# A streaming-encoder layer on eight cores: high parts of two x tiles on VectorE, opening of both operands in four transfers

## The chip, the cores and the metric

The kernel runs on 8 cores of one Trainium2 chip, as one program with different inputs for each core. A time is device microseconds of the slowest core. TensorE multiplies, ScalarE and VectorE prepare operands and read results, GpSimd (POOL) does small row work, and SyncE (SP) issues all DMAs in order on one queue.

## What is computed

One layer: x goes through a token mixer, cross-attention into 256 memory tokens, and a SwiGLU network, each between two RMS norms. Cut to what the change touches:

```python
xn = rmsnorm(x, norm_mix_pre)
h = xn @ w_in                       # q, k, v, g, a, u, sv side by side
loga = log_sigmoid(a @ w_gate_up + b_gate) / 16
cum = cumsum(loga within a chunk of 64)
k_dec = k * exp(cum_end - cum)
u_c = einsum('chk,chv->hkv', k_dec, v)          # per chunk
state = exp(cum_end) * state + u_c              # over all chunks so far
o = q @ state                                    # read at the chunk's end
```

The sequence has 1024 positions of width 1024. The state at a position depends on all positions ahead of it.

## The kernel before

**Tiling.** Core c owns 128 positions. For the recurrence it also needs the k and a columns of every tile ahead of it, so each core goes over its own tile and seven others (`NPRE = 7`; those that don't exist are zero). The seven tiles are called x slabs 0 to 6. Each comes in two forms: transposed columns (`x_tiles[j, 0]`, issued at L396) for the product with `w_ka`, the 272 columns of k and a, and rows (`x_tiles[j, 1]`, L406) for the sum of squares and for the outer product.

**Two-part operands.** TensorE gets each fp32 operand as a high and a low part (fp32r). The high part is a ScalarE copy from `raw` to `high` (L580), the low part is raw minus high by VectorE (L887), written over the raw tile. A product is then three matmuls (L1181 to L1183): high by high, low by high, high by low.

**The opening.** SP issues, in this order (L408 to L429): first half of the core's own x transposed (`actT_raw`, L410), the gain columns (`cols`, 20 KB, L413), first half of `w_ka` (L414), second halves of both, x slab 0 (L396), the own rows (`res`, L417), x slab 1, the gate weights, `rows(0)`, then in turn a slab and the rows of the one before it, with mem and memT in between. ScalarE makes `actT_hi` (L678) and `wka_hi` (L683) per half, VectorE the low parts (L991, L995). GpSimd makes constants first; ten matmuls on them (L1358) keep TensorE at work until the first product.

**The steps.** A loop over i runs on each engine; in step i TensorE does `keys(i)`, 24 matmuls with tile i - 1 (i = 0: the own tile). Between the two halves of `keys(i)` stand the small matmuls of earlier tiles: `gate(i - 2)` (L1234), `suffix(i - 3)` (L1248, L1257), and behind the second half `turn_gate(i - 1)` (L1222), the turning of the a columns. From step 4 on, the outer product of an earlier tile is added.
- ScalarE in step i: exponential and logarithm of the gate (L627, L631), the next high part (L580), `read_ka(i)` (L619, L621), then for some tiles the square of the next rows (L564) with logarithm and exponential of its sum. Ahead of the loop stand slab 0, the square of res, slab 1, `read_ka(0)`, the gate weights and the square of `rows(0)`. The square of tile n + 1's rows uses `rows(n)`.
- `decays(0)` (L637, L640) follows the square of the third rows; TensorE's `turn_gate(2)` waits for it (L1221).
- VectorE: `columns_lo(s)` (low part of slab s), `gate_lo(i)` (L915, for which `turn_gate(i)` waits), `gate_rows` (L924), `gate` (zm, za: L933, L934, for which ScalarE's exponential waits).

TensorE, ScalarE and VectorE each run their own instruction list in order, and meet in semaphores. `slab_landed` and `rows_landed` count DMAs, `xT_hi_ready` and `xT_lo_ready` the parts of the tiles. `high` has five buffers (`NH = 5`), `raw` seven, so no x slab waits for a buffer.

```python
for h in range(2):                                   # ScalarE, L675
    act.wait_ge(ownT_landed[h], 16)
    nc.scalar.activation(actT_hi[:, ks, :], actT_raw[:, ks, :], ACT.Copy)
    act.wait_ge(wka_landed[h], 16)
    for k in range(h * KT // 2, (h + 1) * KT // 2):
        nc.scalar.activation(wka_hi[:, k, :], wka_raw[:, k, :], ACT.Copy, scale=col["mix"][:, k:k + 1])
split_to(0); square_tile(0); rstd_log(0); rstd_exp(0); split_to(1); read_ka(0)
```

Of the kernel before, what the change touches and what calls it, by code (L numbers as in the profile page):

```python
# [45 lines left out]

ORDER = [("x", 7), ("q", 1), ("v", 2), ("sv", 2), ("u", 2), ("g", 2), ("K0", 2), ("wo", 4), ("K1", 2),
# [35 lines left out]
def build(nc, x_tiles, x_own, x_own_t, mem, mem_t, w_ka, columns, weights, w_ffn_c, w_gate, sg_ln_g, sg_ln_b,  # L83
# [14 lines left out]
    SQUARED_AHEAD = (1, 2, 3, TILES - 1)  # L98
    assert D == 1024 and MT == 2

    ctx = ExitStack()
    with ctx:
# [26 lines left out]
        early = region(KT * KA * 4 * 2 + 2 * KT * KW * 4)  # L129
        wka_raw = place("wka_raw", [P, KT, KA], F32, early)  # L130
        wka_lo = place("wka_lo", [P, KT, KA], F32R, early)
        wka_hi = place("wka_hi", [P, KT, KA], F32R, early + KT * KA * 4)
        kxT_hi = place("kxT_hi", [P, KT, KW], F32R, early + KT * KA * 8)
        kxT_lo = place("kxT_lo", [P, KT, KW], F32R, early + KT * KA * 8 + KT * KW * 4)
# [10 lines left out]
        actT_at = region(4 * K)  # L145
        actT_raw = place("actT_raw", [P, KT, P], F32, actT_at)
        actT_lo = place("actT_lo", [P, KT, P], F32R, actT_at)
# [67 lines left out]
        VECTORS = [("mem", KT), ("mix", KT), ("x", KT), ("ffn", KT), ("onorm", HEADS), ("bsp", HEADS)]  # L215
        cols = sbuf("cols", [P, sum(w for _, w in VECTORS)])
# [55 lines left out]
        cols_landed, own_landed = sem("cols_landed"), sem("own_landed")  # L272
        ownT_landed = [sem(f"ownT_landed{h}") for h in range(2)]
        wka_landed = [sem(f"wka_landed{h}") for h in range(2)]
# [5 lines left out]
        own_hi_ready, own_lo_ready = sem("own_hi_ready"), sem("own_lo_ready")  # L280
        squared, log_ready, rstd_ready = sem("squared"), sem("log_ready"), sem("rstd_ready")
# [31 lines left out]


        def hi_of(s):
            return high[:, s % NH, :]
# [65 lines left out]
        def _(sp):  # L382
# [161 lines left out]
        def _(act):  # L544
# [130 lines left out]
            for h in range(2):  # L675
                ks = slice(h * KT // 2, (h + 1) * KT // 2)
                act.wait_ge(ownT_landed[h], 16)
                nc.scalar.activation(actT_hi[:, ks, :], actT_raw[:, ks, :], ACT.Copy).then_inc(own_hi_ready, 1)  # L678
                if h == 0:
                    act.wait_ge(cols_landed, 16)  # L680
                act.wait_ge(wka_landed[h], 16)
                for k in range(h * KT // 2, (h + 1) * KT // 2):
                    nc.scalar.activation(wka_hi[:, k, :], wka_raw[:, k, :], ACT.Copy,  # L683
                                         scale=col["mix"][:, k:k + 1]).then_inc(wka_hi_ready, 1)

            split_to(0)
            square_tile(0)
            rstd_log(0)
            rstd_exp(0)
# [901 lines left out]
```

## Time and profile before

| | us |
|---|---|
| median of 2 runs | 310.25 (310.2 to 310.3) |
| profiled execution | 310.22 |
| its span, slowest core (6) | 308.5 |
| spans of the eight cores | 307.0 to 308.5 |
| TensorE matmul busy | 292.6 (95%) |
| VectorE busy | 239.8 (78%) |
| ScalarE busy | 227.1 (74%) |
| GpSimd busy | 22.6 (7%) |

The span runs from the first to the last instruction of a core. Busy times are sums over the whole span; the stages differ, and the change lies in the first 30 us. A busy TensorE isn't one at its peak, since the ends of pipelined matmuls are modelled. Core 6 is meant wherever no core is named.

### The profile page before, as it was taken

To read this page: it belongs to the slowest core of one execution; us is meant where nothing else is said; L and a number is where in the kernel's file an instruction comes from. 1 tells how busy PE (TensorE), PEld (TensorE's weight loads), DVE (VectorE), ACT (ScalarE), POOL (GpSimd) and SP (SyncE) were. 2 spreads that over 40 slices of the span, in tenths; PEclk is the share of its full clock that TensorE was granted. 3 is DMA by queue.
4 is the path that set the end of the run, shared out by engine and by line. 5 is a ranking of instruction groups with operands and counts; after the bars stand their busy time and mean duration, and the time that the engine had idled before them with its cause. 6 is when DMAs were issued, how large, how long until landed. Compare 5 with 4: busy or idle time off the path is not lost.

```text
span 308.5 us, 4368 instructions; the slowest of 8 cores (307.0 to 308.5 us)
## 1 busy us (share of the span) xinstructions
PE 292.6 (95%) x1630; PEld 256.2 (83%) x1630; DVE 239.8 (78%) x323; ACT 227.1 (74%) x361; POOL 22.6 (7%) x50
## 2 busy tenths in 40 slices
PE   5789999999999999999999999999999999999991
PEld 5678899889987898998888898688888889888881
DVE  0656877999969998869968757699898688988503
ACT  2799999988789977499647556798886488866200
POOL 3001224320002100110000000200000000000001
PEclk9999999999999999999999999998888888888887
DMA  7999965435989999997994989999999899990001
GB/s 174 300 350 331 329 231 187 169 127 179 258 262 308 343 314 314 341 322 245 292 344 129 286 312 296 328 331 344 293 316 333 275 290 321 343 354 23 2 0 68
DMA packets 13974, 79.94 MB, mean 259 GB/s; under 512 B 1664, under 2 KB 2048, under 8 KB 6656
## 3 DMA queue, kind: packets, MB, share of 16 engines
q1 hardware_dynamic: 13952, 79.65, 79.5%
q8 instruction: 13, 0.21, 0.3%
q14 instruction: 9, 0.07, 0.1%
HBM read 79.12 MB, written 0.52 MB: 258 GB/s over the span
## 4 chain that ended last, share of the span: by engine, by line
PE 70%; DVE 7%; ACT 4%; issue 2%; POOL 0%; POOLq 0%; DVEq 0%; ACTq 0%
PE ps L1181 22%; PE ps L1183 22%; PE ps L1182 22%; DVE low L889 3%; PE ps L1344 3%; ACT high L582 1%; DVE low L887 1%; DVE memT_lo L962 1%; DVE res L984 1%; ACT junk L660 0%; ACT L776 0%; ACT sq_junk L564 0%; DVE mix L1080 0%; DVE kd_lo L969 0%; DVE za L934 0%
## 5 line engine op out<-in xcount | busy, mean ns | idle before, releaser
L889 DVE SCALAR_TENSOR_TENSOR low<-raw,cols,high 128x512 fp32r<-128x512 f32 (+3 forms) x80 | 71.8, 957 | 8.9 <-ACT high L582 8.9
L1181 PE MATMUL ps<-high,actT_hi 128*128 128x512 f32 (+1 forms) x184 | 73.4, 399 | 0.2 <-DVE low L889 0.2
L1182 PE MATMUL ps<-high,actT_lo 128*128 128x512 f32 (+1 forms) x184 | 72.5, 394 | 0.0
L887 DVE TENSOR_TENSOR low<-raw,high 128x1024 fp32r<-128x1024 f32 x56 | 66.6, 1227 | 6.3 <-ACT high L580 6.2
L582 ACT ACTIVATE high<-raw,cols 128x512 fp32r<-128x512 f32 (+3 forms) x80 | 65.3, 884 | 8.0 <-PE ps L1183 6.3
L580 ACT ACTIVATE high<-raw 128x1024 fp32r<-128x1024 f32 x56 | 56.4, 1052 | 9.7 <-DMA raw<-in_weights 6.7
L1183 PE MATMUL ps<-low,actT_hi 128*128 128x512 f32 (+1 forms) x144 | 56.4, 392 | 0.0
L1181 PEld LDWEIGHTS ps<-high,actT_hi 128*128 128x128 f32 x184 | 37.2, 202 | 7.3 <-issue 0.6
L1182 PEld LDWEIGHTS ps<-high,actT_lo 128*128 128x128 f32 x184 | 37.1, 202 | 6.1
L1183 PEld LDWEIGHTS ps<-low,actT_hi 128*128 128x128 f32 x144 | 28.7, 199 | 5.3
L889 DVE SCALAR_TENSOR_TENSOR low_extra<-raw_extra,cols,high 128x1024 fp32r<-128x1024 f32 (+1 forms) x20 | 22.5, 1174 | 1.9 <-ACT high L582 1.8
L582 ACT ACTIVATE high<-raw_extra,cols 128x1024 fp32r<-128x1024 f32 (+1 forms) x20 | 20.1, 1057 | 3.0 <-PE ps L1183 3.0
L1181 PE MATMUL ps<-high,hT_hi 128*128 128x512 f32 x44 | 19.2, 436 | 0.0
L1182 PE MATMUL ps<-high,hT_lo 128*128 128x512 f32 x44 | 19.1, 433 | 0.0
L1181 PE MATMUL ps<-memT_hi,high 128*128 128x256 f32 x64 | 18.4, 287 | 0.2 <-DVE low L887 0.2
L1181 PE MATMUL ps<-wka_hi,high 128*128 128x272 f32 x56 | 17.0, 303 | 1.6 <-DVE low L887 1.6
L1183 PE MATMUL ps<-memT_lo,high 128*128 128x256 f32 x64 | 18.1, 283 | 0.0
L1182 PE MATMUL ps<-memT_hi,low 128*128 128x256 f32 x64 | 18.1, 283 | 0.0
L1181 PE MATMUL ps<-kd_hi,high 128*128 128x256 f32 x56 | 17.4, 311 | 0.6 <-DVE kd_lo L969 0.5
L1183 PE MATMUL ps<-wka_lo,high 128*128 128x272 f32 x56 | 16.2, 289 | 0.0
L1182 PE MATMUL ps<-wka_hi,low 128*128 128x272 f32 x56 | 16.1, 288 | 0.0
L1183 PE MATMUL ps<-low_extra,actT_hi 128*128 128x512 f32 (+1 forms) x40 | 16.0, 399 | 0.0
(209 smaller groups left out, 575.0 us busy)
## 6 DMA issues: line engine op xcount, KB each, us to landing
raw<-in_weights SPq DMA_DIRECT2D x46, 1024.0 KB, 10.5
raw_extra<-in_weights SPq DMA_DIRECT2D x10, 1024.0 KB, 9.9
raw<-in_x_tiles SPq DMA_DIRECT2D x14, 512.0 KB, 17.9
raw_extra<-in_w_ffn_c SPq DMA_DIRECT2D x4, 768.0 KB, 8.6
raw<-in_w_ffn_c SPq DMA_DIRECT2D x4, 768.0 KB, 9.9
wka_raw<-in_w_ka SPq DMA_DIRECT2D x2, 544.0 KB, 7.4
mem_raw<-in_mem SPq DMA_DIRECT2D x1, 1024.0 KB, 20.8
memT_raw<-in_mem_t SPq DMA_DIRECT2D x1, 1024.0 KB, 21.3
```

Of the source, the lines that this page charges most:

```text
L580: ins = nc.scalar.activation(hi_of(s)[:, cs], raw_of(s)[:, cs], ACT.Copy)
L582: ins = nc.scalar.activation(hi_of(s)[:, cs], raw_of(s)[:, cs], ACT.Copy, scale=g)
L887: ins = nc.vector.tensor_tensor(lo_of(s)[:, cs], raw_of(s)[:, cs], hi, ALU.subtract)
L889: ins = nc.vector.scalar_tensor_tensor(out=lo_of(s)[:, cs], in0=raw_of(s)[:, cs], scalar=g, in1=hi, op0=ALU.mult, op1=ALU.subtract)
L962: nc.vector.scalar_tensor_tensor(out=memT_lo[:, k, :], in0=memT_raw[:, k, :], scalar=col["mem"][:, k:k + 1], in1=memT_hi[:, k, :].bitcast( ...
L984: nc.vector.scalar_tensor_tensor(out=res[:, qs], in0=ybuf[:, qs], scalar=rstd_y[:, n:n + 1], in1=res[:, qs], op0=ALU.mult, op1=ALU.add).th ...
L1181: nc.tensor.matmul(dst, fh, mh, start=first, stop=False, skip_group_check=True)
L1182: nc.tensor.matmul(dst, fl, mh, start=False, stop=False, skip_group_check=True)
L1183: return nc.tensor.matmul(dst, fh, ml, start=False, stop=last, skip_group_check=True)
L1344: ins = nc.tensor.transpose(ps[:, TBANK[name][part], k * P:(k + 1) * P], src[:, (first + k) * P:(first + k + 1) * P], ident[:, :])
```

## The change

- **Opening.** The own x (transposed) and `w_ka` come in four transfers (pieces) of both operands: piece n holds columns 2n and 2n + 1 of both, 800 fp32 a partition, in one contiguous block of a new input `opening`. The 40 gain columns stand ahead of piece 0. All land in one buffer `open_raw`; ScalarE and VectorE work piece by piece, and `keys(0)` waits for pieces. The low parts get buffers of their own instead of overwriting the raw ones.
- **First x tile in halves.** Slab 0 is two DMAs of 256 KB, two high parts and two low parts of 512 columns; `keys(1)` waits for the first half ahead of its first matmuls and for the second ahead of the other half.
- **Slabs 1 and 2** (`DVE_TILES`). VectorE waits for the DMA, copies raw to `high` and then makes the low part. ScalarE leaves both out. The waits on `xT_hi_ready` count only ScalarE's tiles.
- **Order.** On ScalarE `read_ka(0)` stands where slab 1 stood. On VectorE `columns_lo(1)` comes ahead of `gate_lo(0)`.
- **Warming.** Six matmuls on constants instead of ten.

```diff
+VECTORS = [("mem", 8), ("mix", 8), ("x", 8), ("ffn", 8), ("onorm", HEADS), ("bsp", HEADS)]
+NCOLS = sum(w for _, w in VECTORS)
+PIECES = 4
+PIECE = 2 * (P + KA)
+    DVE_TILES = (1, 2)
...
+        def tiles_of_act(s):
+            return sum(t not in DVE_TILES for t in range(s + 1))
+        def open_x(n):
+            o = NCOLS + n * PIECE
+            return open_raw[:, o:o + 2 * P].rearrange("p (k m) -> p k m", m=P)
...
-            for h in range(2):
-                ks = slice(h * KT // 2, (h + 1) * KT // 2)
-                sp.dma_start(actT_raw[:, ks, :], x_own_t[h].rearrange("p (k n) -> p k n", n=P)).then_inc(
-                    ownT_landed[h], 16)
-                if h == 0:
-                    sp.dma_start(cols[:, :], columns).then_inc(cols_landed, 16)
-                sp.dma_start(wka_raw[:, ks, :], w_ka[h].rearrange("p (k n) -> p k n", n=KA)).then_inc(
-                    wka_landed[h], 16)
-            slab(0)
+            first = NCOLS + PIECE
+            sp.dma_start(open_raw[:, 0:first], opening[0:P * first].rearrange("(p n) -> p n", n=first)).then_inc(
+                open_landed[0], 16)
+            for n in range(1, PIECES):
+                a = NCOLS + n * PIECE
+                o = P * a
+                sp.dma_start(open_raw[:, a:a + PIECE], opening[o:o + P * PIECE].rearrange("(p n) -> p n", n=PIECE)).then_inc(
+                    open_landed[n], 16)
+            sp.dma_start(raw_of(0)[:, 0:D // 2], x_tiles[0, 0, :, 0:D // 2]).then_inc(first_landed, 16)
+            sp.dma_start(raw_of(0)[:, D // 2:D], x_tiles[0, 0, :, D // 2:D]).then_inc(slab_landed[0], 16)
             sp.dma_start(res[:, :], x_own).then_inc(own_landed, 16)
...
-                    split(next_slab[0])
+                    if next_slab[0] not in DVE_TILES:
+                        split(next_slab[0])
...
+            for n in range(PIECES):
+                act.wait_ge(open_landed[n], 16)
+                nc.scalar.activation(actT_hi[:, 2 * n:2 * n + 2, :], open_x(n), ACT.Copy).then_inc(own_hi_ready, 1)
+                for k in range(2 * n, 2 * n + 2):
+                    nc.scalar.activation(wka_hi[:, k, :], open_wka(k), ACT.Copy,
                                          scale=col["mix"][:, k:k + 1]).then_inc(wka_hi_ready, 1)
-            split_to(0)
+            act.wait_ge(first_landed, 16)
+            nc.scalar.activation(hi_of(0)[:, 0:D // 2], raw_of(0)[:, 0:D // 2], ACT.Copy).then_inc(first_hi, 1)
+            act.wait_ge(slab_landed[0], 16)
+            nc.scalar.activation(hi_of(0)[:, D // 2:D], raw_of(0)[:, D // 2:D], ACT.Copy).then_inc(xT_hi_ready, 1)
+            next_slab[0] = 1
             square_tile(0)
             rstd_log(0)
             rstd_exp(0)
+            read_ka(0)
             split_to(1)
-            read_ka(0)
...
             def columns_lo(s):
-                split_half(s, 0, xT_hi_ready, s + 1, xT_lo_ready)
+                if s in DVE_TILES:
+                    dve.wait_ge(slab_landed[RAW_SLOT[s]], 16)
+                    nc.vector.tensor_copy(hi_of(s)[:, 0:D], raw_of(s)[:, 0:D]).then_inc(dve_hi_ready, 1)
+                    split_half(s, 0, dve_hi_ready, DVE_TILES.index(s) + 1, xT_lo_ready)
+                else:
+                    split_half(s, 0, xT_hi_ready, tiles_of_act(s), xT_lo_ready)
...
-            columns_lo(0)
+            dve.wait_ge(first_hi, 1)
+            nc.vector.tensor_tensor(lo_of(0)[:, 0:D // 2], raw_of(0)[:, 0:D // 2], hi_of(0)[:, 0:D // 2].bitcast(F32),
+                                    ALU.subtract).then_inc(first_lo, 1)
+            dve.wait_ge(xT_hi_ready, 1)
+            nc.vector.tensor_tensor(lo_of(0)[:, D // 2:D], raw_of(0)[:, D // 2:D], hi_of(0)[:, D // 2:D].bitcast(F32),
+                                    ALU.subtract).then_inc(xT_lo_ready, 1)
+            columns_lo(1)
             gate_lo(0)
-            columns_lo(1)
...
+                if i == 1:
+                    pe.wait_ge(*((first_lo, 1) if ks[0] == 0 else (xT_lo_ready, 1)))
                 if ks[0] == 0:
-                    if i:
+                    if i > 1:
                         pe.wait_ge(xT_lo_ready, i)
...
-            for _ in range(10):
+            for _ in range(6):
```

## Rows read from the trace of the kernel before

**Rows 1.** The page's first line: span, instructions, and range over the cores.
```profile
span 308.5 us, 4368 instructions; the slowest of 8 cores (307.0 to 308.5 us)
```

**Rows 2.** Busy time of each engine by stretch; count, clock, DMA share, GB/s; core 6.
```profile
core 6: us, PE busy (x) PEld busy (x) DVE busy (x) ACT busy (x) POOL busy (x), PEclk, DMA share, GB/s
40.00:50.00 10.00, 10.00 (x82) 9.89 (x81) 8.05 (x15) 9.79 (x22) 4.12 (x5) 1.00 0.65 230
```

**Rows 3.** Waits of TensorE, 14 to 72 us: total, times, longest.
```profile
PE ps L1181 <- DVE low L887: 1.6, 2, 0.9
PE ps L1222 <- ACT decay L640: 0.6, 1, 0.6
```

**Rows 4.** Spans and mean granted clock of two cores.
```profile
core 3: 307.2 us, clock 0.935
...
core 6: 308.5 us, clock 0.935
```

**Rows 5.** Timeline of ScalarE, core 3: start, duration, engine, line, operation.
```profile
26.26 0.16 ACT L640 ACTIVATE decay<-ps 128x4 f32<-128x4 f32 x1
```

**Rows 6.** Timeline of ScalarE, core 6; in brackets idle time before, and its releaser.
```profile
11.06 1.76 ACT L683 ACTIVATE wka_hi<-wka_raw,cols 128x272 fp32r<-128x272 f32 x4 [0.63 <-DMA wka_raw<-in_w_ka]
12.83 1.06 ACT L580 ACTIVATE high<-raw 128x1024 fp32r<-128x1024 f32 x1
...
18.32 1.06 ACT L564 ACTIVATE sq_junk<-raw 128x1024 f32<-128x1024 f32 x1 [0.26 <-DMA raw<-in_x_tiles]
...
19.94 1.04 ACT L580 ACTIVATE high<-raw 128x1024 fp32r<-128x1024 f32 x1
20.89 0.27 ACT L619 ACTIVATE a_rows<-ps,rstd 128x32 fp32r<-128x32 f32 x1
...
21.41 1.06 ACT L564 ACTIVATE sq_junk<-raw 128x1024 f32<-128x1024 f32 x1
...
25.99 1.06 ACT L564 ACTIVATE sq_junk<-raw 128x1024 f32<-128x1024 f32 x1 [0.58 <-DMA raw<-in_x_tiles]
...
27.88 0.17 ACT L640 ACTIVATE decay<-ps 128x4 f32<-128x4 f32 x1
```

**Rows 7.** Timelines of ScalarE: core 1 (first row), core 5 (the other two).
```profile
25.55 1.06 ACT L564 ACTIVATE sq_junk<-raw 128x1024 f32<-128x1024 f32 x1 [1.22 <-DMA raw<-in_x_tiles]
...
16.16 1.06 ACT L580 ACTIVATE high<-raw 128x1024 fp32r<-128x1024 f32 x1 [0.67 <-DMA raw<-in_x_tiles]
...
21.37 1.06 ACT L564 ACTIVATE sq_junk<-raw 128x1024 f32<-128x1024 f32 x1 [0.22 <-DMA raw<-in_x_tiles]
```

**Rows 8.** Busy time by stretch, columns as in rows 2; core 6.
```profile
0.00:5.00 5.00, 1.22 (x5) 1.22 (x6) 0.57 (x1) 1.91 (x2) 2.72 (x21) 1.00 0.59 128
...
20.00:25.00 5.00, 4.46 (x36) 4.24 (x35) 2.84 (x6) 4.91 (x13) 0.00 (x0) 1.00 1.01 364
```

**Rows 9.** Timeline of VectorE, core 6.
```profile
21.01 1.22 DVE L887 TENSOR_TENSOR low<-raw,high 128x1024 fp32r<-128x1024 f32 x1 [1.02 <-ACT high L580]
...
22.61 0.42 DVE L934 SCALAR_TENSOR_TENSOR za<-zm,ps 128x256 f32<-128x256 f32 x1
```

**Rows 10.** Timeline of TensorE, core 6.
```profile
15.21 0.39 PE L1181 MATMUL ps<-wka_hi,high 128*128 128x272 f32 x1 [0.89 <-DVE low L887]
...
19.28 0.39 PE L1181 MATMUL ps<-wka_hi,high 128*128 128x272 f32 x1 [0.68 <-DVE low L887]
...
23.23 0.33 PE L1222 MATMUL ps<-ident,a_rows 128*128 128x128 f32 x1 [0.54 <-DVE a_rows L915]
...
28.19 0.30 PE L1222 MATMUL ps<-ident,a_rows 128*128 128x128 f32 x1 [0.61 <-ACT decay L640]
```

**Rows 11.** Groups of VectorE by shape: busy us, mean ns, idle before; core 6.
```profile
L1136 DVE TENSOR_SCALAR probs<-probs,den 128x256 f32<-128x256 f32 x4 | 1.1, 350 | 0.0
...
L1070 DVE TENSOR_SCALAR sv_sb<-sv_sb,mv,rstd_ln 128x512 f32<-128x512 f32 x1 | 0.5, 540 | 0.0
```

**Rows 12.** Timeline of TensorE, core 6, two matmuls in a row.
```profile
10.17 0.43 PE L1181 MATMUL ps<-wka_hi,actT_hi 128*128 128x272 f32 x1
10.40 0.43 PE L1182 MATMUL ps<-wka_hi,actT_lo 128*128 128x272 f32 x1
```

More of the change, by code:

```diff
@@ L80, in width, with build @@
     return 2 * HC if SLABS[s][0] == "C" else SW
-def build(nc, x_tiles, x_own, x_own_t, mem, mem_t, w_ka, columns, weights, w_ffn_c, w_gate, sg_ln_g, sg_ln_b,
+def build(nc, x_tiles, x_own, opening, mem, mem_t, weights, w_ffn_c, w_gate, sg_ln_g, sg_ln_b,
           w_spatial, norm_mix_post, norm_x_post, norm_ffn_post, out):
@@ L985, in post_norm @@
                                                    in1=res[:, qs], op0=ALU.mult, op1=ALU.add).then_inc(x_ready, 1)
-            for h in range(2):
-                ks = slice(h * KT // 2, (h + 1) * KT // 2)
-                dve.wait_ge(own_hi_ready, h + 1)
-                nc.vector.tensor_tensor(actT_lo[:, ks, :], actT_raw[:, ks, :], actT_hi[:, ks, :].bitcast(F32),
+            for n in range(PIECES):
+                ks = slice(2 * n, 2 * n + 2)
+                dve.wait_ge(own_hi_ready, n + 1)
+                nc.vector.tensor_tensor(actT_lo[:, ks, :], open_x(n), actT_hi[:, ks, :].bitcast(F32),
                                         ALU.subtract).then_inc(own_lo_ready, 1)
-                for k in range(h * KT // 2, (h + 1) * KT // 2):
+                for k in range(2 * n, 2 * n + 2):
                     dve.wait_ge(wka_hi_ready, k + 1)
-                    nc.vector.scalar_tensor_tensor(out=wka_lo[:, k, :], in0=wka_raw[:, k, :],
+                    nc.vector.scalar_tensor_tensor(out=wka_lo[:, k, :], in0=open_wka(k),
                                                    scalar=col["mix"][:, k:k + 1], in1=wka_hi[:, k, :].bitcast(F32),
@@ L1558 @@
     shared = {
-        "mem": inputs["mem"][0], "mem_t": slabs(inputs["mem"][0].T, KT)[0], "w_ka": slabs(np.concatenate([k, a], axis=1), KT // 2), "columns": columns,
+        "mem": inputs["mem"][0], "mem_t": slabs(inputs["mem"][0].T, KT)[0],
         "weights": weights, "w_ffn_c": slabs(gate_up(2 * D, 2 * D + HC), 1), "w_gate": w_gate,
@@ L1568, in turned, with opening @@
         return tile.reshape(P, KT, P).transpose(2, 1, 0).reshape(P, D)
+    w_ka = np.concatenate([k, a], axis=1).reshape(KT, P, KA)
+    def opening(tile):
+        own = tile.reshape(P, KT, P).transpose(1, 2, 0)
+        pieces = [np.concatenate([own[2 * n], own[2 * n + 1], w_ka[2 * n], w_ka[2 * n + 1]], axis=1)
+                  for n in range(PIECES)]
+        pieces[0] = np.concatenate([columns, pieces[0]], axis=1)
+        return np.concatenate([piece.reshape(-1) for piece in pieces])
     tiles = x.reshape(CORES, P, D)
@@ L1578 @@
         maps.append(dict(shared, x_tiles=before, x_own=np.ascontiguousarray(tiles[c]),
-                         x_own_t=np.ascontiguousarray(
-                             turned(tiles[c]).reshape(P, 2, D // 2).transpose(1, 0, 2))))
+                         opening=opening(tiles[c])))
     nc = bacc.Bacc("TRN2", target_bir_lowering=False, num_devices=CORES)
-    names = ["x_tiles", "x_own", "x_own_t", "mem", "mem_t", "w_ka", "columns", "weights", "w_ffn_c", "w_gate",
+    names = ["x_tiles", "x_own", "opening", "mem", "mem_t", "weights", "w_ffn_c", "w_gate",
              "sg_ln_g", "sg_ln_b", "w_spatial", "norm_mix_post", "norm_x_post", "norm_ffn_post"]
```

42 lines of the change are left out of this document (18 added, 24 removed).

## The prediction

> **What bounds the kernel now.** I read the spans of all cores first, then the page, the busy time by stretch, the waits, and the timelines of ScalarE, VectorE and TensorE of the slowest core over the first 30 us, because every edit lies there. The profiled execution spans 308.5 us on core 6 [rows 1] and took 310.22 us, so 1.7 us lie outside the span; the median of the runs is 310.25 us. From 40 to 50 us TensorE is busy all the time, with 82 matmuls in 10 us or 0.12 us each, and ScalarE is busy for 9.79 of 10 us [rows 2]: two engines are full at once. TensorE's waits between 14 and 72 us are short: 1.6 us for low parts by VectorE and 0.6 us for the decay exponential of ScalarE [rows 3]. So what is won or lost before about 30 us should reach the end, unless a later wait takes it.
>
> One instruction shows where that is settled. ScalarE's decay exponential (L640) starts at 27.88 us on core 6 and at 26.26 us on core 3, and their spans are 308.5 and 307.2 us [rows 4 to 6]: 280.6 and 280.9 us behind that instruction on both. The 1.6 us between the cores at L640 comes out as 1.3 us at the end. The question is therefore how much earlier L640 starts.
>
> What comes before it on ScalarE is an in-order list: square of the rows of tile 0 (x rows of `rows(0)`) at 18.32, high part of the third x tile at 19.94, the two readouts from 20.89, square of the next rows at 21.41, square of the third rows at 25.99, L640 at 27.88 [rows 6]. Two of these squares waited for their DMA: 0.26 us at 18.32 and 0.58 us at 25.99. Core 1 waited 1.22 us for the third rows, and core 5 waited 0.22 us for the second [rows 7]. ScalarE's list and the DMA stream are thus nearly tied: the stream moves 364 GB/s at a full share by 20 to 25 us [rows 8], and all x tiles, rows and weights stand in one line on SP's queue.
>
> **The opening in four transfers.** Bytes, row count and number of transfers ahead of the second x tile stay the same: eight transfers with res and that tile before, eight after, and 1.66 MB of first operands either way. Each piece is a quarter, so the first matmul comes sooner, but the last piece cannot land before the second half of `w_ka` did, at 11.06 us [rows 6]. From there I count ScalarE: one 128x256 high part and two 128x272, at 1.76 / 4 = 0.44 us each [rows 6], end at 12.4; the first half of tile 0 is half of 1.06 us plus some start, 0.6, to 13.0; its low part by VectorE, half of 1.22 plus some start, 0.7 [rows 9], to 13.7. TensorE starts on tile 0 at about 13.7 instead of 15.21 [rows 10]: 1.5 us sooner. The second half is ready by 14.3, ahead of the first half's 12 matmuls, so halving costs nothing more. The `read_ka(0)` that is moved ahead of tile 1 waits for res, as before.
>
> **High parts of tiles 1 and 2 on VectorE.** ScalarE loses two activations of 1.04 to 1.06 us. Start to start one is 20.89 - 19.94 = 0.95 us [rows 6]. VectorE gains two 128x1024 copies. No such copy is in the trace; its nearest rows are two tensor_scalar with SBUF operands, 350 ns at 256 columns and 540 ns at 512 [rows 11]. The line through them gives 0.92 us at 1024. Its bounds are 0.54 us (half the width) and 1.22 us (the two-operand subtraction of the same width [rows 9]). I take 0.9 us. VectorE stood idle for 1.02 us before the low part at 21.01 [rows 9], waiting for just this high part, so the copy takes ScalarE's place in the chain and not other work's. The Trainium skill (VectorE: DVE Perf Modes, the perf-mode tier table) says that an fp32 tensor_copy within SBUF runs two elements a cycle and a tensor_tensor one; by it the copy would be near 0.7 us, and the sum below 0.2 us better on VectorE's side.
>
> Tile 1: it has landed by 16.16 us (core 5 waited for it until then [rows 7]). Copy to 17.1, low part to 18.2, and `gate_lo(0)`, now queued behind it with TensorE's `turn_gate(0)` behind that, to 18.4. The product with tile 1 then starts near 18.5, not 19.28 [rows 10]: 0.8 us sooner.
> Tile 2: rows(0) landed at 18.32; the tile is 0.5 MB behind, 1.45 us at 364 GB/s, so 19.8 us. Copy and low part end at about 21.9, against 21.01 + 1.22 = 22.2. zm and za follow, so za ends at 22.7 against 23.03 [rows 9], and `turn_gate(1)` starts at 22.9 against 23.23 [rows 10]. This is 0.3 us sooner, with a copy of 1.22 us no gain.
>
> **What reaches L640.** ScalarE cannot square rows(0) before 18.32, where it waited. Without the high part of tile 2 it is free for the second rows at 18.32 + (21.41 - 18.32) - 0.95 = 20.46. These rows are 1.05 MB behind rows(0), 2.9 us at 364 GB/s, so they land at 21.2: instead of 0.95 us, 0.2 us is left. Core 5, which waited there, wins nothing. The square of the third rows waited for its DMA until 25.99, and the bytes ahead of it are unchanged: on core 6 nothing is left, and L640 stays at 27.88. TensorE's `turn_gate(2)` at 28.19 waits for L640 [rows 10], so TensorE's 1.5, 0.8 and 0.3 us end in that wait, 0.6 us wide before. Cores that did not wait there keep 0.2 to 0.3 us. Sum, against the profiled execution: 310.22 - 1.5 (TensorE) + 1.5 (back in waits) - 0.2 (ScalarE, on the cores that keep it) = 310.0 us.
>
> **Six instead of ten warming matmuls.** They end before the first piece is converted, and TensorE works at half rate there in any case: matmuls of 272 columns start 0.23 us apart at 10.2 us, the 1.2 GHz level, against 0.12 us later [rows 12, 2]. I cost it at nothing, because the 1.5 us won on tile 0 cover it; without that cover it is a rival.
>
> **The rivals.**
> A. The gain passes. If the third rows land before ScalarE is ready, L640 moves by up to two removed activations, 1.9 us. VectorE's chain caps it at what za gives: 0.3 us with 0.9 us copies, 0.7 us with 0.54 us ones. For: most cores did not wait for the third rows. Against: core 6 and core 1 did, and the slowest core counts. Time 309.3 to 309.8.
> B. The stream itself is earlier. In the first 5 us it moves 128 GB/s at a share of 0.59 [rows 8]; the 20 KB column transfer with 160-byte rows is in there and goes away. If all landings come 0.5 to 1 us sooner, L640 does too: 309.2 to 309.7. Against: all but 20 KB is as large as before. The Trainium skill (DMA: Bandwidth & Descriptors, Specifications) asks for 512 bytes or more in a row for full rate; by it these 128 rows of 160 bytes are slow ones, and this would help B.
> C. Slower: VectorE is last. Its copies are near 1.22 us or more, so za is no earlier than 23.03, and a tile 2 that lands 0.5 us late now goes through copy, low part, zm and za before ScalarE's exponential. It decides from za later than 23.1 us, where ScalarE now takes it. A copy of 1.22 us brings za to 23.0, half a microsecond of a late tile to 23.5: 0.4 us, in full on a core without a DMA wait behind it, and as much again if both copies stretch; 310.3 to 310.8. The clock adds to the same place: if TensorE also runs tiles 0 and 1 at the 1.2 GHz level, each pass of 24 matmuls costs 24 x 0.11 = 2.6 us more; the first lies under the 1.5 us won, the second puts `turn_gate(1)` at about 25 us and L640 about 1.5 us later, 311.7. The Trainium skill (TensorE: Matmul & The Clock Gate, Part 1) makes the slow clock the default that activity lifts; fewer warming matmuls speak against the change by that rule.
> D. Nothing comes of it at all, because a DMA sets L640 on every slowest core: 310.2, inside my main case.
>
> **How the numbers follow.** Main case with D, 309.9 to 310.3: 0.5. A: 0.17. B: 0.15. C with long copies: 0.12; C with the slow clock: 0.04; anything else 0.02. The range 309.0 to 310.9 takes in A, B and the first form of C, and leaves out some 0.1. Faster or slower by over 2%, about what a measurement of this kernel can tell from no change, means 6.2 us. A whole sum of both removed activations and 1.5 us of opening is 3.4 us and doesn't reach it; slower by 6.2 us would need the slow clock over more than two passes. So 0.01 faster, 0.97 within 2%, 0.02 slower.
>
> **What would show it.** In the profile after: the first product with tile 0 near 13.7 and with tile 1 near 18.5; two copies of about 0.9 us on VectorE; squares that wait for DMA at 18.3, 21.2 and 25 to 26 us, with more idle time on ScalarE before them; L640 at 27.6 to 27.9 on the slowest core, and the span 280.6 to 280.9 us behind it. The prediction is wrong if L640 starts more than 0.6 us earlier (then the landings moved), if ScalarE waits for za rather than DMA (C), or if the distance from L640 to the end isn't kept.

## The result, and the profile after

The changed kernel takes 311.1 us in the median (310.58 to 312.64, 15 runs) beside 310.2 us of the kernel before (309.75 to 310.56, 13 runs): a ratio of 1.0041, 95% interval 1.0021 to 1.0061. That is 0.6 to 1.9 us slower. The prediction had 310.0 us, at most 310.9. In some executions the cores of one die run at a lower clock than the others; here and below, ratios leave such executions out and medians do not.

The profiled execution took 310.92 us. Two of its cores, 6 and 7, kept the full TensorE clock to the end and are left out of the comparison; the page is that of core 5. First the page's head, against [rows 1]:

```profile
span 309.2 us, 4357 instructions; the slowest of 8 cores (297.6 to 309.2 us)
...
PE 292.8 (95%) x1622; PEld 254.4 (82%) x1622; DVE 241.1 (78%) x328; ACT 225.4 (73%) x362; POOL 22.8 (7%) x50
```

Busy time by stretch, as in [rows 2] and [rows 8], core 5:

```profile
core 5: us, PE busy (x) PEld busy (x) DVE busy (x) ACT busy (x) POOL busy (x), PEclk, DMA share, GB/s
0.00:5.00 5.00, 1.22 (x5) 1.22 (x6) 0.11 (x1) 1.85 (x3) 2.72 (x21) 1.00 0.56 160
20.00:25.00 5.00, 3.47 (x26) 3.12 (x26) 3.56 (x9) 3.78 (x10) 0.00 (x0) 1.00 1.00 352
40.00:50.00 10.00, 10.00 (x82) 9.90 (x81) 7.41 (x13) 9.77 (x24) 3.73 (x5) 1.00 0.64 226
```

The same core in the kernel before:

```profile
0.00:5.00 5.00, 1.22 (x5) 1.22 (x6) 0.69 (x1) 1.91 (x2) 2.72 (x21) 1.00 0.65 164
20.00:25.00 5.00, 4.84 (x38) 4.60 (x37) 2.99 (x8) 4.68 (x12) 0.00 (x0) 1.00 0.99 347
```

On core 5 the first 5 us move 160 GB/s, beside 164 before. Over the eight cores it is 153 to 174 GB/s, where it was 105 to 164 (128 on core 6), so the start of the stream became faster on most cores. ScalarE is busy for 3.78 of 5 us at 20 to 25 us on core 5, where it was 4.68; the medians of the eight cores are 4.46 and 4.86. The stretch from 40 to 50 us is much as it was.

The timeline of ScalarE, core 5, stands against [rows 6] and [rows 7]; the last row is now L662:

```profile
17.47 1.06 ACT L585 ACTIVATE sq_junk<-raw 128x1024 f32<-128x1024 f32 x1 [1.38 <-DMA raw<-in_x_tiles]
...
21.12 1.06 ACT L585 ACTIVATE sq_junk<-raw 128x1024 f32<-128x1024 f32 x1 [1.19 <-DMA raw<-in_x_tiles]
...
24.97 1.06 ACT L585 ACTIVATE sq_junk<-raw 128x1024 f32<-128x1024 f32 x1
...
26.85 0.17 ACT L662 ACTIVATE decay<-ps 128x4 f32<-128x4 f32 x1
```

And that of VectorE, core 5, against [rows 9]:

```profile
15.13 0.69 DVE L1025 CAST high<-raw 128x1024 fp32r<-128x1024 f32 x1 [1.64 <-DMA raw<-in_x_tiles]
15.86 1.23 DVE L909 TENSOR_TENSOR low<-raw,high 128x1024 fp32r<-128x1024 f32 x1
...
19.34 0.69 DVE L1025 CAST high<-raw 128x1024 fp32r<-128x1024 f32 x1 [1.34 <-DMA raw<-in_x_tiles]
...
21.66 0.42 DVE L956 SCALAR_TENSOR_TENSOR za<-zm,ps 128x256 f32<-128x256 f32 x1
```

Of TensorE, core 5, against [rows 10], the first product with tile 0 and two waits:

```profile
12.95 0.39 PE L1213 MATMUL ps<-wka_hi,high 128*128 128x272 f32 x1
...
17.29 0.33 PE L1257 MATMUL ps<-ident,a_rows 128*128 128x128 f32 x1 [1.06 <-DVE a_rows L937]
...
22.28 0.33 PE L1257 MATMUL ps<-ident,a_rows 128*128 128x128 f32 x1 [1.53 <-DVE a_rows L937]
```

The second of these squares waits for its rows (1.19 us), and the third does not. So it is on all eight cores: 0.70 to 1.19 us of wait for the second rows, none for the third. Before, three cores waited for the second rows (0.09 to 0.57 us) and two for the third.

So the front of the kernel did get faster. The exponential that the prediction used as its gauge (L640, now L662) begins at 26.16 us in the median of the eight cores, and between 25.81 and 26.85; before it was 27.00, between 26.26 and 27.88. That is 0.84 us gained. But the end is later, so something behind the gauge cost more than it gained.

To find it, the stretches between ScalarE's landmarks were laid side by side. These are differences of start times in the timelines of ScalarE, the median over the cores that fell to 0.81 (eight before, six after): from the gauge to the exponential of step 3, on to the copy of `mem_row`, to the high part of `qT`, to the fourth `junk` square of the post-normalizations, and to the end of the span.

```
                     gauge   to e(3)  to mem_row  to qT_hi  to junk(4)   to end   gauge to end
before               27.00    15.89     59.82      51.96      34.16     118.95     280.8
after                26.21    16.19     59.83      52.39      34.77     119.33     282.5
difference           -0.79    +0.30     +0.01      +0.43      +0.61      +0.38      +1.7
```

The loss is in two kinds of place: 0.30 us between 26 and 42 us, and 1.4 us behind 103 us, in the long weight products.

The 0.30 us is visible in VectorE's timeline, core 5:

```profile
35.34 0.23 DVE L937 SCALAR_TENSOR_TENSOR a_rows<-ps,rstd,a_rows 128x16 fp32r<-128x16 f32 x1 [0.39 <-ACT k_sb L643]
35.78 1.23 DVE L909 TENSOR_TENSOR low<-raw,high 128x1024 fp32r<-128x1024 f32 x1 [0.20 <-issue]
36.92 0.48 DVE L976 SCALAR_TENSOR_TENSOR kd<-k_sb,rstd,e_sb 128x256 f32<-128x256 f32 x1
```

The low pass starts 0.44 us behind `a_rows`, with 0.20 us in which VectorE waited for nothing that the profile shows ("issue"). `kd` stands behind it. Before, the same pair is 0.16 us apart on core 5:

```profile
35.59 0.23 DVE L915 SCALAR_TENSOR_TENSOR a_rows<-ps,rstd,a_rows 128x16 fp32r<-128x16 f32 x1 [0.39 <-ACT k_sb L621]
35.75 1.22 DVE L887 TENSOR_TENSOR low<-raw,high 128x1024 fp32r<-128x1024 f32 x1
```

The other loss has no wait at all. Three products in a row of the own tile, core 5, after:

```profile
183.50 0.39 PE L1213 MATMUL ps<-high,actT_hi 128*128 128x512 f32 x1
183.73 0.39 PE L1214 MATMUL ps<-high,actT_lo 128*128 128x512 f32 x1
183.96 0.40 PE L1215 MATMUL ps<-low,actT_hi 128*128 128x512 f32 x1
184.19 0.39 PE L1213 MATMUL ps<-high,actT_hi 128*128 128x512 f32 x1
```

Three take 0.69 us here; before, they start at 183.31, 183.54, 183.76 and 183.99, which is 0.68. The medians over all cores from 115 to 200 us are sharper, start to start: 227 ns for each of the three before; 237, 231 and 232 ns after. The same with `memT` in the stationary place: 237, 231 and 232 instead of 227, and products with 256 columns of `memT` moving went the other way, from 120 to 118. From 208 us on, at the granted clock of 0.812, all of them stand 262 to 263 ns apart in both kernels.

What did the change do to these products? Nothing in the code of that stage. But it replaced the early buffers: they took 8 x 272 x 8 + 2 x 8 x 256 x 4 = 33,792 bytes, and now 32,768 with the 160 of the gain columns ahead. `actT_lo`, `actT_hi`, `memT` and all that follows up to the old place of the columns therefore lie 864 bytes lower, and 864 = 13 x 64 + 32. `raw`, `high` and `low` lie ahead of that place and did not move, so of the operands of these three products only the stationary one has another address. That became the theory.

### The profile page after: what moved, and what is told of

The parts are those of the page before. It is cut to its first block, busy times and chain, and to the rows that moved or that the text cites. A ratio compares the mean times of both kernels' runs of the same rounds, so it can differ in the third digit from the quotient of the medians.

```text
span 309.2 us, 4357 instructions; the slowest of 8 cores (297.6 to 309.2 us)
## 1 busy us (share of the span) xinstructions
PE 292.8 (95%) x1622; PEld 254.4 (82%) x1622; DVE 241.1 (78%) x328; ACT 225.4 (73%) x362; POOL 22.8 (7%) x50
## 4 chain that ended last, share of the span: by engine, by line
PE 70%; DVE 7%; ACT 4%; issue 2%; POOL 0%; POOLq 0%; DVEq 0%; ACTq 0%
PE ps L1213 23%; PE ps L1215 22%; PE ps L1214 22%; DVE low L911 3%; PE ps L1379 3%; ACT high L603 1%; DVE low L909 1%; DVE memT_lo L984 1%; DVE res L1006 1%; ACT junk L682 0%; ACT L798 0%; ACT sq_junk L585 0%; DVE mix L1112 0%; DVE kd_lo L991 0%; DVE za L956 0%
## 5 line engine op out<-in xcount | busy, mean ns | idle before, releaser
L911 DVE SCALAR_TENSOR_TENSOR low<-raw,open_raw,high 128x512 fp32r<-128x512 f32 (+3 forms) x80 | 71.9, 959 | 9.2 <-ACT high L603 9.2
L603 ACT ACTIVATE high<-raw,open_raw 128x512 fp32r<-128x512 f32 (+3 forms) x80 | 65.3, 884 | 9.5 <-PE ps L1215 6.6
L909 DVE TENSOR_TENSOR low<-raw,high 128x1024 fp32r<-128x1024 f32 x55 | 65.3, 1229 | 7.6 <-ACT high L601 7.3
L601 ACT ACTIVATE high<-raw 128x1024 fp32r<-128x1024 f32 x53 | 53.2, 1052 | 11.9 <-DMA raw<-in_weights 8.8
L911 DVE SCALAR_TENSOR_TENSOR low_extra<-raw_extra,open_raw,high 128x1024 fp32r<-128x1024 f32 (+1 forms) x20 | 22.5, 1174 | 2.2 <-ACT high L603 2.0
L603 ACT ACTIVATE high<-raw_extra,open_raw 128x1024 fp32r<-128x1024 f32 (+1 forms) x20 | 20.1, 1057 | 3.0 <-PE ps L1215 3.0
```

Of the source, the lines that this page charges most:

```text
L601: ins = nc.scalar.activation(hi_of(s)[:, cs], raw_of(s)[:, cs], ACT.Copy)
L603: ins = nc.scalar.activation(hi_of(s)[:, cs], raw_of(s)[:, cs], ACT.Copy, scale=g)
L909: ins = nc.vector.tensor_tensor(lo_of(s)[:, cs], raw_of(s)[:, cs], hi, ALU.subtract)
L911: ins = nc.vector.scalar_tensor_tensor(out=lo_of(s)[:, cs], in0=raw_of(s)[:, cs], scalar=g, in1=hi, op0=ALU.mult, op1=ALU.subtract)
```

## The experiments

**Addresses.** Theory: the addresses of the buffers slow the long products. Rival: something of the opening or of VectorE's new work does.

pad864, the changed kernel with everything behind the opening at its old address:

```diff
+        region(864)
         cols_at = region(NCOLS * 4)
```

> The changed kernel with 864 unused bytes a partition ahead of the gain columns, so that every buffer behind the opening's region lies where it lay before the change; nothing else differs. Theory P (placement): the change shifted these buffers by 864 bytes, which puts the stationary operands of nearly all matmuls at 32 modulo 64, and the 512-column matmuls start 231 to 237 ns apart instead of 227. The shift costs about 1.9 us and hides 0.8 us won before L640. Expected: 309.4 us, 512-column matmuls 227 ns apart, distance from the decay exponential to the end 280.8 us. Rival W (later waits): the new order of work makes waits behind 30 us: no change, 311.1 us, distance 282.6 us. Rival C (clock): the spells at half clock near 11 us cost it: 311.1 us too.

Measured 309.75 us beside 309.99 of the kernel before, ratio 0.9989 (0.9973 to 1.0006). The products are 226 to 227 ns apart again, the stretches behind 103 us are 51.96, 34.18 and 118.88 us as before, and the gauge stays early (26.34). The first is still 16.20: the gap of VectorE is not a matter of addresses.

pad32, the same with `region(32)`:

> The changed kernel with 32 unused bytes ahead of the gain columns: buffers behind lie at multiples of 64 bytes again, but not at their old places. Theory P with 64 bytes as the step that matters: 309.4 us, as with 864 bytes. If a larger step matters (128 bytes or more): 310.5 to 311.1 us. Rivals W and C: 311.1 us.

Measured 309.76 us (308.93 to 310.28) beside 309.99, without an interval on record; products 230, 232 and 230 ns apart.

pad_behind, 32 bytes between the opening region and `actT_lo`:

> The changed kernel with the 32 bytes behind the opening's region, so that its contents (w_ka parts, kx, keys, values, and the four extra slabs) stay at 32 modulo 64, and actT, memT and all behind lie at multiples of 64. Theory P with the stationary operands as the cause: nearly all of it comes back, 309.4 to 309.8 us. If the contents of the opening's region are the cause: 311 us. Rivals W and C: 311.1 us.

Measured 309.85 us, ratio 0.9984 (0.9964 to 1.0004), products 229, 231 and 232 ns apart. So the opening region's own place doesn't matter; what lies behind it does. Both variants bring nearly all of the time back, but not the 227 ns.

before_shift32, the kernel before with `region(32)` ahead of its early region:

> The kernel before with 32 unused bytes ahead of the opening's region, nothing else changed. Theory P: 311.9 to 312.1 us (1.7 to 1.9 us slower than before), 512-column matmuls 231 to 237 ns apart. Rivals W and C, which lay nothing on addresses: 310.2 us, the same as before.

Measured 310.58 us (300.22 to 311.16) beside 309.99: some 0.6 us slower, a third of what was expected. Products 235, 233 and 235 ns apart. The direction was right; the pattern was not that of the changed kernel, so "32 bytes off a multiple of 64" isn't the whole rule. The size depends on the clock. Over the cores of all executions with a mean granted clock of 0.932 to 0.938, the median span is 308.4 us beside 307.6 before, 0.8 us more. Over the cores that kept the full clock (0.99 or more) it is 297.6 beside 294.95, 2.7 us more.

before_shift160, the same with `region(160)`, which gives the changed kernel's offsets modulo 1024 (-864 + 1024 = 160). It ran, with open_only, dve_only and cols_apart below, on a chip that kept the full clock to the end in most executions:

> The kernel before with 160 unused bytes ahead of its opening region, so that every later buffer lies 160 bytes higher: the same offsets modulo 1024 as in the changed kernel, which has them 864 bytes lower. If the addresses explain the loss behind 115 us, the 512-column products of high with actT_hi go from 227 ns apart to 237, as in the changed kernel (32 bytes alone gave 233 to 235), and the time is 310.9 to 311.6 us. If only the offset modulo 64 matters, it is as with 32 bytes: 310.4 to 310.8 us. If the addresses don't explain it, 310.0 to 310.3 us.

Measured 300.63 us beside 297.81: ratio 1.0102 (1.0072 to 1.0133), 2.8 us slower, twice the upper end of what was expected. Yet the products are 237, 231 and 232 ns apart, the changed kernel's three figures exactly. Nothing in this kernel differs from the kernel before but 160 unused bytes. That settles the addresses as a cause. Which buffer's address it is, was not separated. Most of the size lies late: from `junk(4)` to the end it needs 108.06 us, and dve_only (below) on the same chip, at the old addresses, 105.91.

shift160_again, the same kernel on a chip that falls to 0.812:

> The kernel before with 160 bytes ahead of its opening region, which at full clock was 2.8 us slower (1.0102). If the addresses cost only where the clock is full: on a chip that falls to 0.812 in the last 100 us, the stretch from the second normalization (about 189 us) to the end is 0.2 to 0.5 us longer than in the kernel before (118.9 us) instead of 2.2 us, and the kernel 1.2 to 1.6 us slower (ratio 1.004 to 1.005). If the clock doesn't matter, it is 2.8 us slower there too (1.009). On a chip at full clock it repeats 1.010.

Measured 311.79 beside 310.29, ratio 1.0044 (1.0028 to 1.0059), and 119.02 us from `junk(4)` to the end, where it is 118.95 in the kernel before, less than the 0.2 to 0.5 us more that were expected. The two stretches ahead of it are 52.43 and 34.77, those of the changed kernel. The same 84 us on core 5, first of shift160_again, then of before_shift160, then of open_only (below), which has the old addresses and the full clock:

```profile
206.00:290.00 84.00, 84.00 (x357) 71.21 (x356) 72.53 (x70) 62.73 (x69) 0.00 (x0) 0.81 0.82 266
```

```profile
206.00:290.00 84.00, 84.00 (x398) 69.10 (x397) 72.72 (x71) 63.91 (x73) 0.00 (x0) 1.00 0.82 277
```

```profile
206.00:290.00 84.00, 82.53 (x398) 69.04 (x396) 72.08 (x72) 62.80 (x73) 0.50 (x2) 1.00 0.79 271
```

At 0.81 TensorE does 357 products there, and 356 in the kernel before: the addresses change nothing. At 1.00 both layouts do 398, but open_only is through with its work inside the stretch (82.53 us busy) and before_shift160 is not. The distances show the difference: from 208 us on, 512-column products start 263 ns apart at 0.812 in both layouts; at 1.00 it is 227 ns in open_only and dve_only, and 230 to 234 in before_shift160. The slower clock covers the fault over a third of the span.

**The front: landings or relief?** Theory L: the earlier landings alone moved the gauge. Theory S: ScalarE's relief did.

open_only, pad864 without the VectorE part:

```diff
-    DVE_TILES = (1, 2)
+    DVE_TILES = ()
```

(with `read_ka(0)` and `columns_lo(1)` back in their old places)

> The changed kernel with its later buffers at their old addresses (864 bytes put ahead of the gain columns), and without the VectorE part: ScalarE makes the high parts of tiles 1 and 2 as before, and the order around the gate is the old one. What stays is the opening in four transfers, the first tile in halves and six warming products. If the earlier landings set the decay exponential (theory L), it begins at 25.8 to 26.9 us as in the changed kernel, and the time is 309.7 to 309.9 us. If ScalarE's relief is what moved it (theory S), it begins at 27.0 us or later and the time is 310.0 to 310.4 us.

Measured 297.51 us, ratio 0.9977 (0.9942 to 1.0012); the gauge at 26.81 in the median. Timeline of ScalarE, core 4:

```profile
17.36 1.06 ACT L586 ACTIVATE sq_junk<-raw 128x1024 f32<-128x1024 f32 x1 [0.44 <-DMA raw<-in_x_tiles]
...
18.98 1.04 ACT L602 ACTIVATE high<-raw 128x1024 fp32r<-128x1024 f32 x1
...
20.46 1.06 ACT L586 ACTIVATE sq_junk<-raw 128x1024 f32<-128x1024 f32 x1
...
26.23 0.17 ACT L663 ACTIVATE decay<-ps 128x4 f32<-128x4 f32 x1
```

And core 7, whose first square starts at the same 17.36:

```profile
22.93 0.42 ACT L650 ACTIVATE za<-za 128x256 f32<-128x256 f32 x1 [0.77 <-DVE za L957]
...
27.05 0.17 ACT L663 ACTIVATE decay<-ps 128x4 f32<-128x4 f32 x1
```

The median hides two groups. On cores 0, 3, 4 and 5 the gauge is at 26.19 to 26.58, as early as in the changed kernel. On cores 1, 2, 6 and 7 it is at 27.05 to 28.73, and these four are the ones whose granted clock was at 0.5 for a spell between 12 and 23 us (on core 7 from 18.4 to 21.8 us). The clock need not be all of it: core 2, the latest, also waited 1.56 us for a tile's DMA.

dve_only, the kernel before with the VectorE part alone:

```diff
+                if s in DVE_TILES:
+                    dve.wait_ge(slab_landed[RAW_SLOT[s]], 16)
+                    nc.vector.tensor_copy(hi_of(s)[:, 0:D], raw_of(s)[:, 0:D]).then_inc(dve_hi_ready, 1)
```

> The kernel before with the VectorE part alone: VectorE copies the high parts of tiles 1 and 2, with the order around the gate moved as in the change; the opening, the six transfers and all addresses are the old ones. Theory L: the landings of the three row tiles don't move (the squares start at 18.3, 21.2 and 25 to 26 us, each after a DMA wait), the decay exponential begins at 26.3 to 27.9 us as before, and the time is 309.9 to 310.3 us. Theory S: the decay exponential comes 0.5 us or more earlier with the landings where they were, and the time is 309.4 to 309.8 us.

Measured 297.27 us, ratio 0.9985 (0.9960 to 1.0009); the gauge at 27.16. Timeline of ScalarE, core 0:

```profile
18.06 1.06 ACT L569 ACTIVATE sq_junk<-raw 128x1024 f32<-128x1024 f32 x1 [0.72 <-DMA raw<-in_x_tiles]
...
21.32 1.06 ACT L569 ACTIVATE sq_junk<-raw 128x1024 f32<-128x1024 f32 x1 [0.81 <-DMA raw<-in_x_tiles]
...
26.00 1.06 ACT L569 ACTIVATE sq_junk<-raw 128x1024 f32<-128x1024 f32 x1 [0.72 <-DMA raw<-in_x_tiles]
...
27.88 0.17 ACT L646 ACTIVATE decay<-ps 128x4 f32<-128x4 f32 x1
```

Theory S fails: with only the VectorE part ScalarE waits for the rows, and the gauge stays (27.16, against 27.10 of before_shift160 on this chip). For theory L speaks the undisturbed half of open_only, looked at after the result: the rows land earlier, ScalarE hardly waits for the second and third, and without any relief the gauge is where the changed kernel has it. From the first square to the gauge ScalarE's own list takes 8.87 us on core 4; the changed kernel, with the relief, takes 9.02 in the median, because it waits for the second rows instead. The stream and ScalarE's list are nearly tied here. This rests on four cores of one execution. What is open is whether the relief helps where the clock falls to 0.5: pad32's cores with such spells from 18.0 and 18.9 us have their gauges at 26.32 and 26.52, those of open_only from 18.4 to 19.3 us at 27.05 to 28.73. That was not tested. Neither kernel has VectorE's gap: both take 15.89 us from the gauge to step 3.

cols_apart and cols_again put the gain columns into a DMA of their own, at the old addresses:

```diff
+            sp.dma_start(open_raw[:, NCOLS:first], rows_of[:, NCOLS:first]).then_inc(open_landed[0], 16)
+            sp.dma_start(open_raw[:, 0:NCOLS], rows_of[:, 0:NCOLS]).then_inc(open_landed[0], 16)
```

pad864_again is pad864 once more, beside cols_again. The three expectations, cols_apart first:

> The changed kernel at the old addresses, but the 40 gain columns (160 bytes a row, as before) are a DMA of their own again instead of a part of piece 0's rows. If the transfer of short rows is what held the stream back in the kernel before, the rows of tile 1 land near 18 us again (17.2 in the changed kernel) and the decay exponential goes back to 26.9 to 27.7 us. If the gain in the landings is that fewer bytes or other orders are ahead, the first square stays at 17.2 to 17.4 us and the exponential at 25.8 to 26.9 us.

> As cols_apart: the 40 gain columns are a DMA of their own with 160-byte rows, at the old addresses, this time beside its control on one chip. If the short rows are what holds the stream back, its first square of tile 1 is 0.4 to 1.0 us later than in pad864_again (17.5 to 18.3 us in the median of the cores, against 17.1 to 17.3) and the decay exponential 0.2 to 0.5 us later. If the later landings of cols_apart were those of its chip, the two agree within 0.15 us.

> The changed kernel with 864 bytes ahead of its gain columns (old addresses behind them), as a control on the same chip as the next two. Expected: decay exponential at 25.9 to 27.0 us, first square of tile 1 at 16.9 to 17.7 us, ratio to the kernel before 0.997 to 0.999 (309.5 to 309.8 us, or 297.0 to 297.4 us at full clock).

cols_apart, one execution on the full-clock chip (297.63 us), had its first square of tile 1's rows at 17.93 us. That is its old place (17.91), but there was no pad864 on that chip, and the gauge, at 26.48, was between the two expectations. On one chip, cols_again has the square at 17.85 and the gauge at 26.81, pad864_again at 17.33 and 26.34: 0.5 us each. Both are in the expected range, though cores of one kernel spread over 1.3 us, so the size is rough. The medians are 311.17 (1.0029; 1.0010 to 1.0049) and 311.16 us (1.0009; 0.9987 to 1.0030) beside 310.85. The second is above what was expected of it, 309.5 to 309.8, and by the median time alone pad864 is no better here than the changed kernel (311.26, below). Core by core it is: with a mean granted clock of 0.932 to 0.938 the median span is 307.8 us (55 core spans), 307.8 in the kernel before (139) and 309.2 in the changed kernel (27). What lengthens many executions on this chip is a clock that falls earlier on some cores: in the trace of cols_again cores 4 to 7 fall to 0.812 at 190 us instead of 205, and need 120.4 to 120.6 us from `junk(4)` to the end, the others 118.7 to 119.0. Half or more of the earlier landings thus comes from folding the 160-byte rows into others; whether it is their length or the transfer more was not told apart.

after_again, the changed kernel on the same chip:

> The changed kernel itself beside the kernel before, once more. The theory now: from 115 us its 512-column products with the turned activations start 231 to 237 ns apart instead of 227, where TensorE has the full clock; where the granted clock is 0.812 both kernels give 262 ns, and the addresses cost nothing. So the loss depends on how much of the span runs at full clock. If this chip gives 0.81 in the last 100 us (the kernel before at about 310 us), the changed kernel is 0.8 to 1.4 us slower (311.0); if it gives the full clock to the end (the kernel before at about 297.8 us), it is 1.7 to 2.3 us slower (299.8): the 2.8 us of the 160-byte shift less the 0.8 us that the opening gains. If the loss came from something of the opening instead, it is 0.9 us on either chip.

Measured 311.26 us beside 310.85, so 0.4 us slower, less than expected, on a chip where before itself scatters from 309.8 to 312.0. The stretches are the same as the first time, to 0.1 us: 16.19, 59.84, 52.45, 34.77 and 119.27.

**The gap on VectorE.** three_more is pad864 with three one-column copies ahead of VectorE's wait for the gate:

```diff
+            for n in range(3):
+                nc.vector.tensor_copy(spare[:, n:n + 1], wka_hi[:, 0, n:n + 1].bitcast(F32))
             dve.wait_ge(wg_hi_ready, 1)
```

three_more_again is the same kernel on another chip:

> pad864 with three one-column copies more on VectorE, just ahead of its wait for the gate's high part, where it is idle. In the changed kernel the second low pass behind a_rows of step 4 starts 0.44 us behind it instead of 0.15 (a gap of 0.20 us in which VectorE waits for nothing that the profile shows), on every core, and 0.3 us are lost there. If this gap hangs on the position in VectorE's list of instructions, three more ahead of it move it elsewhere: the low pass starts 0.15 us behind a_rows and the time from the decay exponential to the step 3 exponential goes back from 16.2 to 15.9 us, the whole kernel 0.2 to 0.3 us under pad864_again. If it hangs on what the pass reads or waits for, it stays, and the time is that of pad864_again.

> The version that keeps the change's earlier exponential and takes back both losses behind it: old addresses, and the gap of VectorE moved off its path. By the sum it is 0.75 us faster than the kernel before (the decay exponential 0.75 us earlier, the distance behind it as before: 280.6 to 280.8 us at 0.812, 267.7 at full clock): ratio 0.9965 to 0.9985. If the earlier comparison (0.9952 to 1.0038) hid a loss elsewhere, the ratio is 1.000 or more.

In these two the gap is gone. Timeline of VectorE, three_more_again, core 5:

```profile
34.75 0.23 DVE L939 SCALAR_TENSOR_TENSOR a_rows<-ps,rstd,a_rows 128x16 fp32r<-128x16 f32 x1 [0.38 <-ACT k_sb L645]
34.90 1.22 DVE L911 TENSOR_TENSOR low<-raw,high 128x1024 fp32r<-128x1024 f32 x1
36.04 0.48 DVE L978 SCALAR_TENSOR_TENSOR kd<-k_sb,rstd,e_sb 128x256 f32<-128x256 f32 x1
```

0.15 us again on every core of both. From the gauge to step 3 it is 15.89 to 15.92 us in three_more_again. In three_more six cores have 15.89 or 15.90, and cores 0 and 3, whose granted clock was 0.5 from 22.7 to 26.2 us, 16.00 and 16.16. More instructions made that stretch 0.30 us shorter, so the gap hangs on what stands ahead of it in VectorE's list, not on the data or a wait of this pass. What in the sequencer it is was not tried.

The time, though: 310.01 us beside 310.85, ratio 0.9995 (0.9952 to 1.0038), and in the second comparison 310.58 beside 310.29, ratio 1.0010 (0.9994 to 1.0027). The first interval still allows the 0.75 us gain that the sum gave; the second does not. Core by core, at a mean granted clock of 0.932 to 0.938, the median span is 307.5 us beside 307.8 in the first comparison and 307.4 beside 307.85 in the second, so 0.3 to 0.45 us arrive on a typical core, but not in the time of the slowest. Part of the rest is seen on the earliest core. Its gauge is at 25.55 us, first of all; its span, 307.5 us, is no shorter than the others'. Core 2, the timeline of ScalarE, then that of VectorE, then TensorE's waits from 152 to 191 us:

```profile
25.55 0.17 ACT L664 ACTIVATE decay<-ps 128x4 f32<-128x4 f32 x1
...
157.81 2.01 ACT L603 ACTIVATE high<-raw 128x1024 fp32r<-128x1024 f32 x2 [3.50 <-DMA raw<-in_weights]
```

```profile
158.90 2.36 DVE L911 TENSOR_TENSOR low<-raw,high 128x1024 fp32r<-128x1024 f32 x2 [3.31 <-ACT high L603]
...
162.50 0.68 DVE L1164 TENSOR_TENSOR probs<-ps,mem_row 128x512 f32<-128x512 f32 x1
```

```profile
PE ps L1383 <- DVE probs L1172: 0.8, 1, 0.8
```

A weight slab lands after it is wanted; its low part stands ahead of the softmax in VectorE's list; TensorE waits 0.8 us for the probabilities. The stretch from `qT_hi` to `junk(4)` is 35.16 us on this core instead of 34.18, and 0.2 to 0.6 longer on three others. Both a core of open_only and one of cols_apart show the same, with 35.35 and 35.37. In the one profile of the kernel before no core does. But it isn't the early cores that pay: those two have gauges of 27.39 and 26.27 us, and dve_only, whose front gained nothing, has cores of 34.73 and 34.46 at gauges of 27.31 and 27.38. So a late weight slab at about 158 us takes up to 1.2 us from some cores, whether their front was early or late. Why it comes late on them is open, and moving that transfer was not tried.

## Why the prediction was wrong

- **The step that failed:** "280.6 and 280.9 us behind that instruction on both", and from it that whatever is won or lost before 30 us decides. The distance became 282.5 us. The prediction priced each edit by its instructions and DMAs, and never the edit to the buffer list. Behind 103 us the loss is 1.4 us, in the long products, and VectorE's gap costs 0.30 us. pad864 and three_more took back the one and the other; before_shift160 made the first loss alone. Of the 1.4 us, 160 bytes alone make about 1.1 at the same clock (shift160_again: 52.43, 34.77 and 119.02); the last 0.3, behind `junk(4)`, they do not, and the cores of one profile differ by more there (118.5 to 119.3 before). That 310.0 is no farther from 311.1 is luck in part: a gain of 0.8 us was missed as well as a loss of 1.7.
- **Landings (second miss):** "the bytes ahead of it are unchanged" and so "nothing is left" of the gain on core 6. The first rows' square came 0.8 us earlier in the median (17.13 against 17.91). This was rival B, with a chance of 0.15, and its condition (0.5 to 1 us sooner) was met: 0.84 us at the gauge. Its reason held at least in part: cols_again gives 0.5 us of it. The Trainium skill (DMA: Bandwidth & Descriptors, Specifications), which wants 512 bytes or more in a row for full rate, agrees in direction. Rival B's time, 309.2 to 309.7, would have been that of the measured gauge with the distance kept: 310.2 - 0.8 = 309.4.
- **One core as the bound:** the third square's DMA wait of 0.58 us on core 6 was read as the limit of the kernel. On six of eight cores there was none, and from the first rows' square on ScalarE's own list set the gauge (8.87 us on cores 0, 2 and 7). After the change no core waits for the third rows and all wait for the second (0.70 to 1.19 us). So the account of the second rows was right in kind: they take nearly all of ScalarE's relief. That the third rows hold the gauge at 27.88 was wrong; on core 6 it came at 26.05.
- **VectorE's copy:** taken at 0.9 us, measured 0.69 on both. The line through two tensor_scalar rows was a poor neighbour; its bounds held. The other estimate, near 0.7, from the two elements a cycle in the Trainium skill (VectorE: DVE Perf Modes, the perf-mode tier table), was right: this trace agrees, 0.69 us beside 1.22 to 1.23 for the subtraction of the same width.
- **TensorE in front:** tile 0 at 12.95 on core 5, and 12.75 to 13.87 over the cores, against 13.7 predicted; tile 1 at 17.39 (17.25 to 17.61), against 18.5; `turn_gate(1)`'s transpose at 22.28, against 22.9. Right in kind: its wait for `a_rows` is 1.53 us on this core where it was 0.16 (0.52 to 1.53 over the cores, 0.16 to 0.54 before), so what TensorE won went into waits.
- **Six warming products:** costed at nothing. The granted clock was 0.5 for 3.4 us on cores 3 and 4, from 12.4 and 10.6 us, and their gauges are at 26.20 and 26.43, within the others' spread. In this execution rival C's slow clock lay under the cover, and nothing had to be paid. It isn't always so: in the profiles of kernels with six warming products, nine cores of 88 had such a spell that began at 18 to 23 us, among them the latest gauge of all (28.73, open_only). Of the 40 cores with ten warming products none had. Whether the four products less are the reason was not tested.
- **Rivals A, C and D:** That ScalarE's relief (A) passes is not shown: without the landings it moved nothing (27.16), and the undisturbed cores of open_only reach the early gauge without it. VectorE (C) was not last: `za` at 21.66. D was wrong: something came of it, and was lost elsewhere.

## What to carry to other kernels

A change to the buffer list is an edit to every stage that uses a buffer behind it: keep the later addresses fixed with a pad when you measure a change, and pad the kernel before the same way, to learn what they alone cost. Read the limit of a stage on all cores: the slowest core of one execution may wait for something that holds no other core. Before a median over cores decides between two theories, look whether some of them were disturbed, here by a granted clock of 0.5, and compare cores at the same granted clock. A gain in front that the whole time doesn't show can still be there core by core.

## What the runs showed of the hardware

- The addresses of buffers set the pace of 512-column fp32r products at full clock: 227 ns start to start in the old place, 237, 231 and 232 ns with 160 bytes more, and 1% of the kernel's time (1.0102). Products with 256 columns of `memT` moving went the other way, 120 to 118 ns. At the granted clock of 0.812 there is no effect: 263 ns. A multiple of 64 isn't enough for the best (pad32: 230 to 232), and which bits and which buffer matter is open.
- VectorE can lose 0.20 us of issue at one place of its list of instructions, on all cores and in every run of that list; three small instructions ahead of it removed it.
- One of the four chips of the experiments kept the full clock to the end in most executions: 297.8 us for the kernel before, where the others took 310.0 to 310.9. In the profiles of the others most cores fall to 0.812 at 203 to 207 us, some at 190, and some not at all.
